# The output multiplication of the dilated attention tiles: strided reads and a row write instead of row reads and a strided write

### What does this kernel compute?

```python
x = x + 0.5 * swiglu(rmsnorm(x, g1), ...)
h = rmsnorm(x, g_mix); proj = h @ w_in            # q, k, v of both kinds of heads, RoPE on 16 dims
a_out = diff_attention(dq, dk, dv, lam)           # 4 heads
# dilated: for (window, dilation) in ((128, 1), (512, 4), (2048, 16)):
#   o, lse = banded softmax attention of the positions that are equal modulo dilation
wts = jax.nn.softmax(jnp.stack(lses), axis=0)
b_out = jnp.sum(wts[..., None] * jnp.stack(outs), axis=0)
x = x + jnp.concatenate([a_out, b_out], -1) @ w_out
x = x + 0.5 * swiglu(rmsnorm(x, g2), ...)
return rmsnorm(x, g_final)
```

### What does the change do?

The same product of the same elements is walked in the other order: before, the walk goes along `i` within `r`, so both inputs are read in a row and the output is written at a step of 16 bfloat16 (32 bytes); after, it goes along `r` within `i`, so the output is written in a row and both inputs are read at a step of 32 float32 (128 bytes). Nothing else differs.

```diff
     def dve_tile_mul(e, tile):
         e.wait_ge(act_nr, tile.k + 1)
-        e.tensor_tensor(out=mixB[:, tile.u, tile.t * 512:(tile.t + 1) * 512].rearrange("p (i r) -> p r i", r=16),
-                        in0=xy[:, 0, :].rearrange("p (r i) -> p r i", r=16),
-                        in1=xy[:, 1, :].rearrange("p (r i) -> p r i", r=16), op=ALU.mult).then_inc(dve_mul, 1)
+        e.tensor_tensor(out=mixB[:, tile.u, tile.t * 512:(tile.t + 1) * 512].rearrange("p (i r) -> p i r", r=16),
+                        in0=xy[:, 0, :].rearrange("p (r i) -> p i r", r=16),
+                        in1=xy[:, 1, :].rearrange("p (r i) -> p i r", r=16), op=ALU.mult).then_inc(dve_mul, 1)
```

### Where does the old version spend its time?

How to read it: one execution, slowest core, us unless ns; L and a number is a source line. 1 busy time by engine, 2 the same in 40 slices (tenths; PEclk the granted TensorE clock), 3 DMA queues, 4 the chain that set the end, 5 groups by cost and what they waited for, 6 DMA issues and landing times.

```text
span 3055.2 us, 53459 instructions; the slowest of 8 cores (3043.4 to 3055.2 us)
## 1 busy us (share of the span) xinstructions
PE 2818.4 (92%) x17908; PEld 1396.0 (46%) x18192; DVE 1477.9 (48%) x2225; ACT 1169.6 (38%) x1868; POOL 511.5 (17%) x576
## 2 busy tenths in 40 slices
PE   5999999888888899999999999988888889999998
PEld 2444444444445444444444444444444554444444
DVE  3354326687555633413354523267775556234225
ACT  4211016566666630110371110267666675101114
POOL 0010010454333000001000100025443320010010
PEclk9999999999999999999999999999999999999999
DMA  6242030110003121323365422101000031131132
GB/s 163 42 70 35 8 56 11 22 15 16 13 14 64 22 49 18 52 42 49 69 180 151 70 42 40 27 11 16 15 15 12 12 63 22 28 55 32 18 56 111
DMA packets 62611, 138.05 MB, mean 45 GB/s; under 512 B 7952, under 2 KB 8080, under 8 KB 62352
## 3 DMA queue, kind: packets, MB, share of 16 engines
q0 software_dynamic: 47232, 86.00, 17.6%
q1 hardware_dynamic: 15120, 48.60, 4.7%
HBM read 203.79 MB, written 16.78 MB: 72 GB/s over the span
## 4 chain that ended last, share of the span: by engine, by line
PE 76%; DVE 9%; issue 7%; ACT 5%; DMA 2%; POOL 1%; DVEq 0%; ACTq 0%; another core or an unknown queue 0%; SPq 0%; POOLq 0%
PE pall L642 19%; PE pall L650 19%; PE pall L665 17%; PE pall L718 6%; PE pall L881 3%; PE pall L832 3%; ACT U L1100 3%; PE pall L723 2%; DVE U L1324 2%; PE pall L760 2%; DVE U L1345 1%; PE pall L847 1%; PE pall L624 1%; PE pall L775 1%; DVE x_sb L1209 1%
## 5 line engine op out<-in xcount | busy, mean ns | idle before, releaser
L1054 ACT ACTIVATE U<-pall 128x512 f32<-128x512 f32 x352 | 210.2, 597 | 1374.8 <-PE pall L642 1369.1
L1218 DVE TENSOR_TENSOR U<-U,pall 128x512 bf16<-128x512 f32 x352 | 242.1, 688 | 902.6 <-PE pall L650 883.2
L642 PE MATMUL pall<-hT,U 128*128 128x512 bf16 x2762 | 664.5, 381 | 11.4 <-DVE hT L1197 5.9
L650 PE MATMUL pall<-hT,U 128*128 128x512 bf16 x2756 | 663.8, 381 | 7.3 <-DVE U L1218 2.8
L665 PE MATMUL pall<-U 128*128 128x512 bf16 x2753 | 611.8, 379 | 3.5 <-DVE x_sb L1209 0.2
L1100 ACT ACTIVATE U<-pall 128x1024 bf16<-128x1024 f32 (+1 forms) x472 | 430.8, 935 | 158.0 <-PE pall L760 114.1
L1209 DVE SCALAR_TENSOR_TENSOR x_sb<-pall,x_sb 128x512 f32<-128x512 f32 x512 | 351.7, 691 | 205.9 <-PE pall L665 187.7
L650 PEld LDWEIGHTS pall<-hT,U 128*128 128x128 bf16 x2816 | 276.3, 98 | 340.5 <-issue 11.5
L642 PEld LDWEIGHTS pall<-hT,U 128*128 128x128 bf16 x2816 | 275.5, 98 | 341.5 <-issue 15.9
L665 PEld LDWEIGHTS pall<-U 128*128 128x128 bf16 x2816 | 273.9, 98 | 323.4 <-issue 0.9
L718 PE MATMUL pall<-hT,U 128*128 128x512 bf16 x1207 | 302.6, 389 | 33.0 <-DVE U L1324 20.3
(11 more groups left out here) (96 smaller groups left out, 2068.0 us busy)
## 6 DMA issues: line engine op xcount, KB each, us to landing
U<-ffn_gate POOLq DMA_DIRECT2D x88, 256.0 KB, 6.4
U<-ffn_up POOLq DMA_DIRECT2D x88, 256.0 KB, 7.1
U<-ffn_down POOLq DMA_DIRECT2D x88, 256.0 KB, 7.3
x_sb<-x SPq DMA_DIRECT2D x32, 512.0 KB, 15.9
y<-U SPq DMA_DIRECT2D x32, 512.0 KB, 3.5
U<-w_in POOLq DMA_DIRECT2D x48, 256.0 KB, 3.7
U<-x SPq DMA_DIRECT2D x16, 512.0 KB, 4.7
U<-w_out POOLq DMA_DIRECT2D x16, 256.0 KB, 8.9
```

The costliest lines, as they stand in the source:

```text
L642: ins = e.matmul(pb[k], lhsT=wg_r[:, c % NWG, dc, :], rhs=hT[:, dc, ts], start=dc == 0, stop=dc == 7)
L650: ins = e.matmul(pb[2 + k], lhsT=wu_r[:, c % NWG, dc, :], rhs=hT[:, dc, ts], start=dc == 0, stop=dc == 7)
L1054: e.activation(out=sg[:, k, :], in_=pb[k], func=AF.Silu).then_inc(act_silu, 1)
L1218: e.tensor_tensor(out=aT[:, c % 8, tq * 512:(tq + 1) * 512], in0=sg[:, k, :], in1=pb[2 + k], op=ALU.mult).then_inc(dve_aT, 1)
```

### What were the times without the change?

| what | us |
|---|---|
| median of 3 runs | 3055.13 |
| lowest of 3 runs | 3054.85 |
| the profiled execution's own time | 3056.77 |
| span of the profile (slowest core, core 2) | 3055.2 |
| busy in it: TensorE (PE) | 2818.4 (92%) |
| busy: VectorE (DVE) | 1477.9 (48%) |
| busy: ScalarE (ACT) | 1169.6 (38%) |
| busy: GpSimd (POOL) | 511.5 (17%) |

### Faster or slower?

Run time went down by 0.98%.

| | before | after |
|---|---|---|
| median | 3055.13 us | 3025.23 us |
| ratio after to before | | 0.9902, 95% interval 0.9887 to 0.9918 |
| the profiled execution's own time | 3056.77 us | 3024.22 us |
| span of the slowest core | 3055.2 us | 3022.4 us |
| VectorE busy in it | 1477.9 us | 1429.7 us |

Some executions of every kernel run several per cent longer at a lower clock of one die, and the ratios leave these out.

What follows compares the result with a forecast made beforehand. TensorE was taken to set the pace, held mostly by VectorE's fixed order. Free reads would gain 20 us (3035 us), reads at about 1.3 us two thirds (some 3042 us); the forecast between was 3040 us, range 3028 to 3066.

Steps and rivals of the forecast that it cites:

- The strided write is what makes the multiplication dear: VectorE's output multiplication takes 2499 ns against 686 ns for a like product written in a row; about 1.8 us is the write.
- Strided reads that cost something: Two strided reads leave the output multiplication at about 1.3 us; two thirds of the free-read gain, some 3042 us.
- The way to the other side: Each strided read costs as much as the write; multiplication about 4.5 us, some 3090 us; slower by over 2% 0.03.
- The first and the last tile lie on the path: In each four-tile unit the first multiplication counts 1.2 us, the last 1.0, the middle two 0.3 together.
- What the path gains: With free reads 2.5 us a unit, 20 us for eight units; at about 1.3 us a multiplication, two thirds of it.
- free reads: If the strided reads cost nothing, 58 us leave VectorE, 20 us of it on the path, giving 3035 us.
- the forecast's shares: Path gain of each unit by tile with free reads: first 1.2 us, middle two 0.3 together, last 1.0.

### Why was the prediction wrong?

The change cut the output multiplication of the dilated tiles from 2499 to 1308 ns on VectorE, 38.1 us over 32 of them, and the kernel became 29.9 us faster, 3025.23 us; the forecast was 3040 us, between 3028 and 3066. The main cause is that VectorE, which TensorE waits for in these units, is held for a shorter time, above all at the first and the last of the four tiles of each unit. With VectorE held for 2541 ns again, by two products with strided reads and row writes, the kernel took 3049.37 us, and with the change made for the first and last tiles alone the ratio to the kernel before was 0.9928, against 0.9902 for all four.

- *The strided write is what makes the multiplication dear, by 1.8 us.* Right, a little too high: without any stride it takes 684 ns in the median, with two strided reads 1150, with the strided write 2344, so the write costs 1.66 us. The mean of 2499 ns also holds multiplications that met GpSimd.
- *Strided reads that cost something, at about 1.3 us.* The figure came out, 1308 ns on average, but by luck: it was one of two values named without a row that prices strided reads, and the forecast took a time between them. The way to the other side, reads as dear as the write for each operand (4.5 us), didn't come: both together added 0.47 us.
- *The first and the last tile lie on the path, the two in the middle hardly.* Right for three of the four: with only the first and the last changed the kernel was 22 us faster, with only the middle two 3 us. From multiplication to multiplication the second tile gained 0.18 us, but the third 0.65.
- *What the path gains: 2.5 us a unit if the reads were free, two thirds of that at 1.3 us, so 13 us in all.* This is the step that failed. Measured from multiplication to multiplication, a unit gained 3.72 us, 29.8 us for eight, more than the 20 us that the forecast gave even to free reads. The shares had been judged from where the instructions stand in the timeline and not added up from rows. Against the forecast's shares at 1.3 us (0.8 us for the first tile, 0.2 for the middle two, 0.7 for the last) the intervals gained 1.06, 0.83 and 1.83 us. The step also let the worth grow with every ns saved: with the multiplication at 854 ns, 454 ns less once more, the kernel was only 5 us faster again.

The forecast counted TensorE's waits for VectorE alone. The traces show three things beside them.

The first is ScalarE, in the third tile. Its Ln of the denominators waits for VectorE's add, which stands behind the multiplication, and the exponentials for the next mask stand behind the Ln. This wait fell from 1.05 to 0.38 us on average, and the interval became 0.65 us shorter, 5 us over the eight units. With the middle tiles changed alone the wait was 0.38 us too, with the first and last alone 1.05, and with VectorE held by two products 1.07.

The second is TensorE's clock. Before, in a unit where the clock fell, TensorE waited twice for 1.1 us after the last tile's multiplication began, was busy 0.86 and 0.91 us in two stretches of 2 us, and then ran at a granted clock of 0.50, so that eight projection matmuls took 3.29 us instead of 1.89. The clock fell there in 31 of 64 units before and in none after; the clock time lost in the dilated units fell from 10.7 to 2.6 us per core. Five matmuls thrown into the first of these gaps, with VectorE's work as before, left 2 such falls, and the two products without a strided write had 20, so idleness was their cause. For the worth of the clock in the change there is an estimate from one profile of each kernel: with these matmuls in the kernels before and after, the change took 21.6 us off the two sequences, and without them 26.1, so some 4.5 us; the lost clock that the change won back there, 8.1 us, is the most that it can be. The time of the whole kernel, ratio 0.999 with an interval from 0.9964 to 1.0017 for the matmuls in the kernel before, doesn't settle it. The Trainium skill, "TensorE: Matmul & The Clock Gate", section "HAM oscillation — how this bites in real kernels", tells of a matmul kernel that loses its clock in the wait of every tile; the trace agrees in that the clock fell after TensorE had stood idle, here in two gaps of 1.1 us.

The third is the masks. They became shorter, 1050 instead of 1144 ns over 144 of them, 13.7 us of VectorE. Before, 86 of these 144 masks of 128x1024 overlapped an elementwise instruction of GpSimd and took 1.44 us on average, and 58 did not and took 0.70 us; after, it was 72 at 1.41 us and 72 at 0.69 us: fewer meet, at the same price. A shorter multiplication lets the mask start ahead of GpSimd: behind the first tile's multiplication it takes 1.46 us on average before and 0.71 after. The Trainium skill, "SBUF — State Buffer", section "SBUF: two separate sides", says that VectorE and GpSimd contend for one pair of ports, which one of them holds for a whole instruction; the trace agrees in that one of the two is stretched each time, the mask in the kernel before, GpSimd (2.63 us) with the two products. What the collisions cost on the path was not tried by itself. The nearest to it is the first tile with two products: VectorE was held 0.13 us less than by the strided write, the mask behind was 0.73 us shorter, and the interval 0.61 us.

That first tile is also where most of the gain lies that the two products left, some 10 us (interval 2 to 19): 0.61 us of the 1.02 us a unit by the intervals. The rest, 0.15 us in the second tile's interval and 0.28 in the last, was not told apart; 3 us less lost clock per core (7.6 against 10.7 us) goes with the last. Open is the split of the last tile's 1.83 us among the shorter multiplication, the mask behind it and the clock.

### What carries over to other kernels?

Where a reordering must be in an elementwise VectorE instruction, try its stride on the reads and keep the write in a row; here that took 1.15 us instead of 2.34. When an engine that TensorE waits for gets shorter, count beside the wait itself what the wait did to TensorE's clock, which third engine's work waits as well (here ScalarE's), and what the instructions behind it will now run beside. Then look for where it ends: the next 0.45 us of the same instruction gave a third of its length.

### What did the runs show of the hardware that was not expected?

A strided write of 512 bfloat16 at steps of 32 bytes cost 3.4 times the product in a row (2344 against 684 ns, medians), while two strided float32 reads at steps of 128 bytes cost 1.7 times (1150 ns). Beside a GpSimd instruction each of the three forms grew by nearly the same 1.6 to 1.7 us, to 4006, 2770 and 2359 ns at the most. And TensorE's granted clock fell to half after two waits of 1.1 us with work in between, without one long pause.
